# Modulation columns of a two-network transformer kernel: transposes and a VectorE sum instead of one-column products

**Trace summary.** How to read it: one execution, slowest core, us unless ns; L and a number is a source line. 1 busy time by engine, 2 the same in 40 slices (tenths; PEclk the granted TensorE clock), 3 DMA queues, 4 the chain that set the end, 5 groups by cost and what they waited for, 6 DMA issues and landing times.

```text
span 3813.4 us, 43212 instructions
## 1 busy us (share of the span) xinstructions
PE 3550.7 (93%) x18038; PEld 2891.3 (76%) x18038; DVE 1929.5 (51%) x2633; ACT 1352.2 (35%) x1896; POOL 143.8 (4%) x108
## 2 busy tenths in 40 slices
PE   7899988999999999899997998999889999979998
PEld 2685557888888755688886777888778888778887
DVE  5436446777444444465545554433354545554333
ACT  3322343422323333353345445422343323353223
POOL 0000000000000000000000003100210000040001
PEclk9999998999999999999998999999999999989998
DMA  4431003444444230145532221233232323212321
GB/s 174 132 116 56 12 23 112 142 151 155 148 127 128 89 105 1 45 133 186 180 124 63 59 60 46 95 100 100 67 83 67 90 67 80 81 56 89 100 97 47
DMA packets 366625, 360.68 MB, mean 95 GB/s; under 512 B 65071, under 2 KB 312030, under 8 KB 365023
## 3 DMA queue, kind: packets, MB, share of 16 engines
q1 hardware_dynamic: 366211, 357.84, 30.5%
q10 hardware_dynamic: 220, 0.07, 0.0%
HBM read 350.02 MB, written 4.72 MB: 93 GB/s over the span
## 4 chain that ended last, share of the span: by engine, by line
PE 45%; ACT 5%; DVE 5%; issue 2%; POOL 1%; DMA 0%; SPq 0%; POOLq 0%; DVEq 0%; ACTq 0%
PE ps L402 39%; DVE second_w_lo L548 1%; ACT second_w_hi L489 1%; PE ps L2518 1%; DVE r_st L2412 1%; ACT second_scr L684 1%; PE ps L2539 1%; PE ps L2541 1%; PE ps L2291 1%; POOL sums L466 1%; POOL sq L463 1%; PE ps L2528 1%; DVE x_res L869 0%; PE ps L2268 0%; DVE second_scr L867 0%
## 5 line engine op out<-in xcount | busy, mean ns | idle before, releaser
L402 PE MATMUL ps<-second_h_hi,second_w_hi 128*128 128x512 f32 (+1 forms) x2216 | 832.9, 376 | 51.2 <-DVE second_h_lo L895 17.0
L402 PE MATMUL ps<-second_h_lo,second_w_hi 128*128 128x512 f32 (+1 forms) x2216 | 813.2, 367 | 0.0
L402 PE MATMUL ps<-second_h_hi,second_w_lo 128*128 128x512 f32 (+1 forms) x2216 | 812.8, 367 | 0.0
L548 DVE TENSOR_TENSOR second_w_lo<-ring,second_w_hi 128x2048 fp32r<-128x2048 f32 (+2 forms) x176 | 390.6, 2220 | 480.8 <-ACT second_w_hi L489 480.8
L402 PEld LDWEIGHTS ps<-second_h_hi,second_w_hi 128*128 128x128 f32 x2216 | 432.2, 195 | 119.7 <-issue 27.4
L402 PEld LDWEIGHTS ps<-second_h_lo,second_w_hi 128*128 128x128 f32 x2216 | 432.2, 195 | 63.5 <-issue 1.7
L402 PEld LDWEIGHTS ps<-second_h_hi,second_w_lo 128*128 128x128 f32 x2216 | 430.4, 194 | 65.4
L489 ACT ACTIVATE second_w_hi<-ring 128x2048 fp32r<-128x2048 f32 (+2 forms) x176 | 311.5, 1770 | 342.6 <-PE ps L402 334.7
L402 PE MATMUL ps<-h_mix_hi,w_hi 128*128 128x512 f32 (+3 forms) x776 | 274.3, 354 | 26.6 <-DVE h_mix_lo L711 18.7
L402 PE MATMUL ps<-h_mix_lo,w_hi 128*128 128x512 f32 (+3 forms) x776 | 271.1, 349 | 0.0
L402 PE MATMUL ps<-h_mix_hi,w_lo 128*128 128x512 f32 (+3 forms) x776 | 270.4, 349 | 0.0
(11 more groups left out here) (401 smaller groups left out, 5803.5 us busy)
## 6 DMA issues: line engine op xcount, KB each, us to landing
ring<-in_w_mlp SPq DMA_DIRECT2D x64, 1024.0 KB, 5.3
side_w<-in_ada_w SPq DMA_DIRECT2D x96, 512.0 KB, 4.3
ring<-in_ffn_w_in SPq DMA_DIRECT2D x44, 1024.0 KB, 5.1
side_w<-in_w_mod SPq DMA_DIRECT2D x80, 512.0 KB, 3.8
ring<-in_attn_w_in SPq DMA_DIRECT2D x48, 512.0 KB, 5.2
ring<-in_hgrn_w_in SPq DMA_DIRECT2D x32, 512.0 KB, 4.8
ring<-in_ffn_w_out SPq DMA_DIRECT2D x16, 1024.0 KB, 4.9
ring<-in_w_in SPq DMA_DIRECT2D x14, 1024.0 KB, 5.4
```

The lines of the kernel that those rows point to most:

```text
L402: mm = pe.matmul(acc, lhsT, rhs, start=k == 0 and wp == ap, stop=k == j.kt - 1 and wp == 1)
L548: dve.tensor_tensor(unit.place(unit.slot[1]), unit.place(M.ring[:, u % RING, :]), unit.place(unit.slot[0]), ALU.subtract).then_inc(*S.w_lo ...
```

**Starting point.**

| | before |
|---|---|
| time, median of 3 runs | 3810.97 us (3810.53 to 3815.62) |
| the profiled execution's own time | 3815.24 us |
| its span | 3813.4 us |
| TensorE matmul busy | 3550.7 us (93%) |
| TensorE weight load busy | 2891.3 us (76%) |
| VectorE busy | 1929.5 us (51%) |
| ScalarE busy | 1352.2 us (35%) |
| mean granted TensorE clock | 0.964 of full speed |
| instructions of L1045 (sums over partitions) | 512 matmul, 512 weight load records |
| instructions of L1085 (bias and store) | 64, median 155 ns |

**Task.**

```python
def modulation(cvec, w_mod, b_mod):
    m = (jax.nn.silu(cvec) @ w_mod + b_mod).reshape(-1, 1, N_MOD * D_MODEL)
    return jnp.split(m, N_MOD, axis=-1)

def modulate(h, shift, scale):
    return h * (1.0 + scale) + shift

def first_block(...):
    for l in range(DEPTH):
        sh1, sc1, g1, sh2, sc2, g2 = modulation(c, w_mod[l], b_mod[l])
        csh1, csc1, cg1, csh2, csc2, cg2 = modulation(c_ctx, w_mod[l], b_mod[l])
        hx = modulate(rms_norm(x, norm1_g[l]), sh1, sc1)
        px = hx @ w_in[l]
        ...
        x = x + g1 * heads_out(att_x, px, hy, w_out[l])
        x = x + g2 * sq_relu_mlp(modulate(rms_norm(x, norm2_g[l]), sh2, sc2), w_mlp1[l], w_mlp2[l])
        ...

def second_block(...):
    cond = jax.nn.silu(c)
    for layer in range(DEPTH):
        mod = (cond @ ada_w[layer] + ada_b[layer])[:, None, :]
        sh1, sc1, g1, sh2, sc2, g2 = jnp.split(mod, 6, axis=-1)
        ...
```

**Modification.** The eight (or four) one-column products with a column of ones become four transposes per accumulator into bank 6 of the PSUM, 128 x 512 in all, and one VectorE reduction over each turned block of 128. Each accumulator now has a turn of its own: the transposes of a turn wait for the reduction of the turn before, the reduction waits for the transposes, and the bias is added in place afterwards. The transposes of the first accumulator stand half a job earlier in TensorE's queue than the products did, those of the second 1.1 jobs later.

```diff
+        self.side_turn = signal("side_turn", "side_sums_transposed")
...
-            yield self.summed_at(u)
-            if u:
-                pe.wait_ge(S.side_done.sem, S.side_done.at(u))
-            pe.wait_ge(S.side_acc.sem, S.side_acc.at(u + 1))
             for c in range(side.n):
+                yield self.summed_at(u) - 0.5 + 1.1 * c
+                turn = self.turns[u] + c
+                if turn:
+                    pe.wait_ge(S.side_sum.sem, S.side_sum.at(turn))
+                pe.wait_ge(S.side_acc.sem, S.side_acc.at(u + 1))
                 sums = self.column(u, c)
                 for b in range(4):
                     part = sums[:, b * P:(b + 1) * P] if len(sums.shape) == 2 else \
                         sums[:, b // 2, b % 2 * P:(b % 2 + 1) * P]
-                    mm = pe.matmul(M.ps[:, self.SUM_BANK, 4 * c + b:4 * c + b + 1], part, M.ones[:, 0:1], start=True,
-                                   stop=True)
-            mm.then_inc(*S.side_sum.one)
+                    tr = pe.transpose(M.ps[:, self.SUM_BANK, b * P:(b + 1) * P], part, M.ident[:, :])
+                tr.then_inc(*S.side_turn.one)
...
-                    dve.wait_ge(S.side_sum.sem, S.side_sum.at(u - 1))
+                    dve.wait_ge(S.side_turn.sem, S.side_turn.at(self.turns[u - 1]))
...
-            yield sides.summed_at(u) + 1
-            dve.wait_ge(S.side_sum.sem, S.side_sum.at(u + 1))
             for c in range(side.n):
-                o = dve.tensor_tensor(M.mods[side.s][:, 4 * j:4 * j + 4, c], M.ps[:, sides.SUM_BANK, 4 * c:4 * c + 4],
-                                      M.vec[:, 4 * j + side.bias:4 * j + side.bias + 4], ALU.add)
+                yield sides.summed_at(u) + c
+                turn = sides.turns[u] + c + 1
+                column = M.mods[side.s][:, 4 * j:4 * j + 4, c]
+                dve.wait_ge(S.side_turn.sem, S.side_turn.at(turn))
+                dve.tensor_reduce(column, M.ps[:, sides.SUM_BANK, :].rearrange("p (b n) -> p b n", n=P), AX, ALU.add)\
+                    .then_inc(*S.side_sum.one)
+                dve.wait_ge(S.side_sum.sem, S.side_sum.at(turn))
+                o = dve.tensor_tensor(column, column, M.vec[:, 4 * j + side.bias:4 * j + side.bias + 4], ALU.add)
             o.then_inc(*S.side_done.one)
```

More of the change, by code:

```diff
@@ L1000, in __init__ @@
         self.gains, self.lag, self.free = gains, lag, free
-        self.times, self.done = [start], [0]
+        self.times, self.done, self.turns = [start], [0], [0]
         for side, _ in plan:
+            self.turns.append(self.turns[-1] + side.n)
             self.times.append(self.times[-1] + pitch[side.n - 1])
```

**Predicted.** The prediction took TensorE to bound the kernel where the change acts. From 3811 us it took 25 us saved on TensorE's queue and added 4 us of waits for VectorE, giving 3790 us, range 3774 to 3806 us.

**After the run.** Slower: a run takes 1.4% more time than it did.

The changed kernel takes 3867.87 us (median of 4 runs, 3864.01 to 3870.32) against 3811.70 us beside it (3810.53 to 3815.62). It is slower by 56 us; the ratio is 1.0145 with a 95% interval of 1.0127 to 1.0162. The forecast was 3790 us.

What follows compares the result with a forecast made beforehand.

Steps and rivals of the forecast that it cites:

- TensorE bounds the kernel there, and VectorE has room: Between 600 and 1300 us TensorE is busy 669.8 of 700 us, VectorE only 422.8; savings on TensorE come off almost whole.
- The transposes save 25 us of TensorE's queue: In the sums of 64 accumulators, 54 us of products go and 29 us of transposes come on TensorE.
- VectorE gets some 50 us more: On VectorE, 64 reductions of 0.67 us and waits of about 0.1 us add some 50 us, mostly in idle time.
- I take 4 us back: Near the norms, and at second accumulators' transposes waiting for the first's reduction, TensorE waits for VectorE: 4 us added.
- The way to a slower kernel: Reductions delay VectorE's weight splits and evacuations; TensorE stands still 0.8 us at most of 64 turns: 3837 us; slower: chance 0.09.

**Why the prediction was wrong.**

**The main cause.** The changed kernel is 56 us slower because TensorE stands still for 62.6 us in front of 17 of the 20 second turns (a turn is the transposes of one accumulator and their reduction; 20 of the 44 units have two accumulators). The transposes of a unit's second accumulator use the same bank as those of the first, so they wait for the first one's reduction, and that reduction was put into VectorE's in-order queue behind the evacuation of a job that TensorE had finished only 0.6 of a job before, with weight splits and accumulation steps ahead of it in many places. Moving the reduction one job forward in VectorE's queue, with nothing else altered, brought the ratio to the kernel before from 1.0145 to 0.9980 and the waits from 62.6 to 3.9 us. Moving the second transposes 0.9 of a job back on TensorE instead brought it to 0.9978.

**"TensorE bounds the kernel there, and VectorE has room": right.** The kernel before with 64 reductions added on VectorE, for which TensorE never waited, took 1.0003 of its time.

**"The transposes save 25 us of TensorE's queue": right.** Where the waits were nearly alike (both accumulators in turns two jobs apart), transposes and reductions against one-column products and copies made 25.5 us by ratio (16 to 36 us by the intervals). The form in the trace showed it ahead: a one-column float32 product stands there as two records 0.106 us apart, a transpose as one of 0.113 us. Whether a record has one column or 128 hardly matters in these rows; what counts is how many there are.

**"VectorE gets some 50 us more": right in size** (a reduction of 0.685 us against the estimate of 0.67; busy time up by 43 us), and as harmless as said.

**"I take 4 us back" for TensorE's waits: this term failed.** It measured 62.6 us for the turn waits and another 8.9 us (14.1 against 5.2) for accumulators, for which TensorE asks half a job sooner than before. The wait was named, with the reason ("may stand behind a weight split"), but its size was taken without any working, instead of by laying the two queues side by side. The numbers were in the trace of before: after the last product of a job with 512 columns ScalarE needs 0.60 + 0.63 + 0.63 us to evacuate it, and 1.90 us more if a weight tile is due; VectorE then does 0.69 us of the evacuation, 2.29 us of the split and up to 1.4 us of accumulation, and only then the reduction of 0.69. From the end of the job to the end of the reduction that is 3.2 to 4.6 us without a split (1.86 + 0.69 + 0.69, and the accumulation), and 8.1 us with one (1.86 + 1.90 + 2.29 + 1.4 + 0.69, since the split waits for ScalarE). TensorE needs 24 products of 0.227 us for such a job, 5.4 us, and comes to ask after 0.6 of it, 3.3 us. So a second turn waits for 0 to 1.3 us without a split and for 4.8 us with one, and 20 of them for tens of us and not for 4. This estimate does not cover the two longest stops, 8.5 and 8.0 us: there VectorE had steps of the residual and the norm ahead of the reduction too.

**The way to a slower kernel: half right.** It supposed that the reductions delay VectorE's splits and evacuations, and that TensorE stands still for 0.8 us at most of the 64 turns, 51 us. The first was not what cost the time: the reductions alone, added to the kernel before, changed nothing clear of noise. TensorE did stand still at the turns, but there were 17 stops of 3.7 us on average, all in units with two accumulators. The 24 units with one have no turn shortly before them, and showed none.

**The ledger.** By the waits it is 62.6 + 8.9 - 25 = 46.5 us of the 56. The rest lies in TensorE's busy time. In the profiled executions TensorE is idle for 65.7 us more than before (328.4 against 262.7, span less busy time) and busy for only 12.6 us less, not 25. The same 17782 matmul records take less busy time where there are few stops: first the changed kernel, then the one with the reduction a job earlier, with the second transposes 2 jobs behind the first, and with the first ones also put back by half a job:

```profile
PE 3538.1 (92%) x17782; PEld 2869.7 (74%) x17782; DVE 1972.7 (51%) x2697; ACT 1352.6 (35%) x1896; POOL 143.8 (4%) x108
PE 3519.1 (93%) x17782; PEld 2856.6 (75%) x17782; DVE 1973.0 (52%) x2697; ACT 1352.0 (36%) x1896; POOL 144.3 (4%) x108
PE 3523.2 (93%) x17782; PEld 2860.2 (75%) x17782; DVE 1972.0 (52%) x2697; ACT 1352.0 (36%) x1896; POOL 143.8 (4%) x108
PE 3518.8 (93%) x17782; PEld 2857.0 (75%) x17782; DVE 1971.8 (52%) x2697; ACT 1351.9 (36%) x1896; POOL 143.7 (4%) x108
```

So the stops also lengthened the work between them, by 15 to 19 us. Each figure is of one execution, and two kernels with the same program on TensorE (before, and before with the reductions added) differ by 4.7 us. The clock is the likely way: the mean granted clock was 0.960 in the changed kernel and 0.965 to 0.966 in the other three. That it makes up all of the difference is not shown. The TensorE page of the Trainium skill (TensorE: Matmul & The Clock Gate, section "HAM oscillation — how this bites in real kernels") says that waits between groups of matmuls, for DMA in its kernel, put the clock back to half. The trace agrees: after a stop of 4.68 us the granted clock was 0.52 over the next 5 us, and matmuls that had started 0.23 us apart started 0.43 us apart.

With both places put right (the first transposes where the products had stood, the second 1.5 jobs behind them), the kernel took 3792.20 us, 0.9947 of before. The gain of 20 us is near the 21 us that had been forecast for the change, but by other terms: TensorE was busy for 31.9 us less and idle for 11.0 us more than in the kernel before, where the forecast had 25 and 4. How much of that agreement is luck is open. What failed in the change is its places in the queues and not the exchange of products for transposes.

**What to carry to other kernels.**

A new handshake between two in-order queues is to be priced by its place: from the trace, list what the other engine does between the moment its input is there and the new instruction, and compare that with how far the waiting engine gets meanwhile. The length of the new instruction may matter little beside that: here one of 0.155 us made TensorE wait for 48.8 us where one of 0.685 us made it wait for 62.6 us. If a buffer is used twice in a row, put the two uses further apart than the slowest stretch of the other queue. And a float32 product with a single column cost TensorE about twice as much as a float32 transpose here (0.21 against 0.11 us), so sums over partitions can be had cheaper by transposing, if another engine has time for the rest.

**What the runs showed of the hardware.**

- In a stream, four float32 transposes of 128x128 hold TensorE for 0.36 us and four one-column float32 products for 0.85 us, although the first write 128 times as many columns. A single transpose lasts 272 ns from start to end. The section "Part 4: PE-mode transpose" of the same page of the Trainium skill gives about 275 ns in a kernel's context for bfloat16; this case agrees for float32, but what a stream of them costs is less than half of it.
- Stops of TensorE cost more than their length. Between 600 and 1300 us of the changed kernel the granted clock was 0.95 against 0.97, in a kernel whose TensorE had less to do. The same matmul records kept TensorE busy for 3538.1 us with 17 stops at the turns, and for 3519.1 us with 3.
- 44 us of added reductions on an engine that was busy for half of the time cost 1.5 us, within the interval; 10 us of copies in the wrong place came with 48.8 us of waits.
